# Mixing the first two prompt tiles as one pair, with the single tile moved to the end

### What does this kernel compute?

```python
a = RMSNorm(h); z = a @ w_in
h += concat(gated_delta_net(z), forgetting_attention(z)) @ w_out      # "mixing"; both carry state from tile to tile
# PEER: 16384 one-neuron experts, 8 heads, two key sets of 128, top 16 of each and of their sums
q = (RMSNorm(h) @ w_q).reshape(T, 8, 2, 128)
s = einsum('thcd,cnd->thcn', q, keys);  sv, si = top_k(s, 16)
cand = sv[:, :, 0, :, None] + sv[:, :, 1, None, :];  cv, ci = top_k(cand, 16)
e = i1 * 128 + i2;  gate = softmax(cv)                  # 128 experts for each token
act = einsum('thkd,td->thk', u_tab[e], xb)              # U rows: 1024 floats for each token and expert
h += einsum('thk,thkd->td', gate * gelu(act), v_tab[e]) # V rows: the same size
h += (p @ w_ple_proj) * sigmoid(RMSNorm(h) @ w_ple_gate)
y = RMSNorm(h)
```

### What was edited?

The sample becomes tile 3, and the groups become (0, 1), (2, 3), (4, 5), (6, 7), (8): the pair of prompt tiles 0 and 1 is mixed first, the last prompt tile (tile 8) alone at the end. Group g is now mixed in steps 2g and 2g+1. The special first step falls away; step 1 has a plan of its own, in which the experts of lane a (tile 0) are chosen head by head ahead of lane b's, and 64 of its U rows are gathered in the last 32 slots, while VectorE finishes lane b's choice. The other 64 follow in step 2. All V rows of tile 0 are in steps 3 and 4, as for any other tile. The sums for lane a's indices get a work space of their own (eq_first). Waits that named a step's parity or group are renumbered.

```diff
-SAMPLE = 2
+SAMPLE = 3
 COUNT = TILES + 1
-GROUPS = [(0,), (1, 2), (3, 4), (5, 6), (7, 8)]
+GROUPS = [(0, 1), (2, 3), (4, 5), (6, 7), (8,)]
+EARLY = 64
...
+def plan_lead():
+
+    plan = [[name for name in own if name not in ("rows", "wq0")] for own in plan_pair()[SLOTS:SLOTS + 36]]
+    lag = {1: 0, 2: 1, 4: 2, 5: 3}
     for j in range(HP):
-        plan += [f"wq{j}", f"scores{j}", f"halves{j}"] + ([f"pairs{j // 2}"] if j % 2 else [])
-    return [plan + ["load_x"] + ["pick_gate.a"] * 7]
+        plan += [[f"wq{j}"], [f"scores{j}"], [f"half{j}.a"]]
+        if j % 2:
+            plan[-1].append(f"couple{j // 2}.a")
+        if j in lag:
+            plan[-1].append(f"half{lag[j]}.b")
+    plan += [["load_x"]] + [["pick_gate.a"]] * 7
+    rest = [f"half{j}.b" for j in range(4, HP)] + [f"couple{n}.b" for n in range(HP // 2)] + ["pick_gate.b"] * 7
+    late = [[] for _ in range(EARLY // 2)]
+    late[0].append("rows")
+    for n, name in enumerate(rest):
+        late[n * len(late) // len(rest)].append(name)
+    return plan + late
...
-PLANS = [plan_first()]
-for _s in range(1, STEPS):
-    PLANS.append(plan_pair()[0:SLOTS] if _s % 2 else plan_pair()[SLOTS:])
+PLANS = []
+for _s in range(STEPS):
+    PLANS.append(plan_lead() if _s == 1 else plan_pair()[SLOTS:] if _s % 2 else plan_pair()[0:SLOTS])
...
 def weighed_in(s):
-    return 0 if s == 2 else within(s - 3) if s >= 4 else None
+    return within(s - 3)
...
 def u_tile(s):
-    return 0 if s == 1 else within(s - 2) if s >= 3 else None
+    return 0 if s == 1 else within(s - 2)
...
 def group_in(s):
-    g = (s + 1) // 2
+    g = s // 2
     return g if g < len(GROUPS) else None
...
+    _all, _front, _back = range(HEAD, SLOTS), range(HEAD, 32), range(32, SLOTS)
+    _t = u_tile(_s)
+    if _t is not None:
+        _us = [("u", _t, j) for j in range(u_picks(_t))]
+        if _s == 1:
+            _placed += spread(_us[:EARLY], range(len(_step) - EARLY // 2, len(_step)), 2)
+        elif _s == 2:
+            _placed += spread(_us[EARLY:], _all)
+        elif _s % 2 and len(_us) == PICKS:
+            _placed += spread(_us[:84], _front) + spread(_us[84:], _back)
+        else:
+            _placed += spread(_us, _all)
```

More of the change, by code:

```diff
@@ L251, in plan_pair @@
     return plan
[L254 to L274, removed]
-    for j in range(HP):
-        plan += [f"wq{j}", f"scores{j}", f"halves{j}"] + ([f"pairs{j // 2}"] if j % 2 else [])
-    return [plan + ["load_x"] + ["pick_gate.a"] * 7]
@@ L280 @@
 STEPS = COUNT + 4
-PLANS = [plan_first()]
-for _s in range(1, STEPS):
-    PLANS.append(plan_pair()[0:SLOTS] if _s % 2 else plan_pair()[SLOTS:])
+PLANS = []
+for _s in range(STEPS):
+    PLANS.append(plan_lead() if _s == 1 else plan_pair()[SLOTS:] if _s % 2 else plan_pair()[0:SLOTS])
+BASE = [sum(len(own) for own in PLANS[:_s]) for _s in range(STEPS)]
 TAIL_STAGES = {"tail_load", "tail_norm", "tail_fin", "h2_sum", *TAIL_PIECES}
@@ L303, in group_in @@
 def group_in(s):
-    g = (s + 1) // 2
+    g = s // 2
     return g if g < len(GROUPS) else None
 def weighed_at(i):
-    return 2 if i == 0 else i + 3
+    return i + 3
 def tail_at(i):
@@ L342 @@
     _placed = []
[L343 to L366, removed]
+    _all, _front, _back = range(HEAD, SLOTS), range(HEAD, 32), range(32, SLOTS)
[10 more added lines that the diff above has]
+            _placed += spread(_us, _all)
+    _t = within(_s - 3)
+    if _t is not None:
+        _n = rows_of(_t)
+        _vs = [("v", _t, j) for j in range(_n)]
+        if _t == SAMPLE:
+            _placed += spread(_vs, _all, 2)
+        elif _s % 2:
+            _placed += spread(_vs[:28], _front, 2) + spread(_vs[28:_n - OVER], _back, 2)
+        else:
+            _placed += spread(_vs[:_n - OVER], _all, 2)
+    _t = within(_s - 4)
+    if _t is not None and _t != SAMPLE:
+        _placed += spread([("v", _t, j) for j in range(P - OVER, P)], range(HEAD), 2)
     for _slot, _e in _placed:
@@ L370 @@
 NUMBER = {e: n for n, e in enumerate(e for _step in GATHERS for own in _step for e in own)}
-V_SLOT = {e: SLOTS * _s + _k for _s, _step in enumerate(GATHERS) for _k, own in enumerate(_step) for e in own
+V_SLOT = {e: BASE[_s] + _k for _s, _step in enumerate(GATHERS) for _k, own in enumerate(_step) for e in own
           if e[0] == "v"}
@@ L499, in build @@
         eq = part(0, 2048, a=HP)
-        eq2 = part(8, 2048, a=HP)
+        eq_other = part(8, 2048, a=HP)
+        eq_first = part(38, 2048, a=HP)
         tT = part(38, 1024, a=DK)
@@ L825, in tail_load @@
                     if g is not None:
-                        own = GROUPS[g] if tail_at(i) % 2 == 0 else GROUPS[g - 1]
+                        own = GROUPS[g] if tail_at(i) % 2 else GROUPS[g - 1]
                         act.wait_ge(*till("p_tr", own[-1]))
@@ L1017, in x_again @@
                         act.wait_ge(*till("s_mm", GROUPS[g][-1]))
-                    elif g >= 2:
+                    elif g >= 1:
                         act.wait_ge(*till("xn_loaded", GROUPS[g - 1][-1]))
@@ L1130, in weigh @@
                     pe.wait_ge(*till("w_ready", i))
-                    if s % 2 == 0 and g is not None:
+                    if s % 2 and g is not None:
                         pe.wait_ge(*till("aux_ready", GROUPS[g][-1]))
-                    elif s % 2 and s // 2 < len(GROUPS):
-                        pe.wait_ge(*till("sc_out", s // 2))
+                    elif s % 2 == 0 and s // 2 <= len(GROUPS):
+                        pe.wait_ge(*till("sc_out", s // 2 - 1))
                     if tail_tile(s - 1) is not None:
@@ L1146, in tail_norm @@
                         pe.wait_ge(*till("tT_ready", i - 1))
-                    if s % 2 == 0 and g is not None:
+                    if s % 2 and g is not None:
                         pe.wait_ge(*till("kst_ready", GROUPS[g][-1]))
-                    elif s % 2 and s // 2 < len(GROUPS):
-                        pe.wait_ge(*till("idxT_ready", GROUPS[s // 2][-1]))
+                    elif s % 2 == 0 and s // 2 <= len(GROUPS):
+                        pe.wait_ge(*till("idxT_ready", GROUPS[s // 2 - 1][-1]))
                     pe.wait_ge(*till("p_loaded", i))
@@ L1206, in turn_conv @@
                     elif g >= 1:
-                        s = 2 * g - 1
+                        s = 2 * g
                         pe.wait_ge(*till("idxT_ready", i - 1))
@@ L1333, in fox_o @@
                         pe.wait_ge(*till("o_out", i, h))
-                    elif LANE_OF[i] == 1 and weighed_in(2 * GROUP_OF[i]) is not None:
-                        pe.wait_ge(*till("wT_ready", weighed_in(2 * GROUP_OF[i])))
+                    elif LANE_OF[i] == 1 and weighed_in(2 * GROUP_OF[i] + 1) is not None:
+                        pe.wait_ge(*till("wT_ready", weighed_in(2 * GROUP_OF[i] + 1)))
                     for n, own in enumerate(chunks_of(i)):
@@ L1359, in mix_a @@
                         pe.wait_ge(*till("mt_ready", i + 1))
+                    elif LANE_OF[i] == 0:
+                        pe.wait_ge(*till("kst_ready", i))
                     else:
@@ L1370, in store_keys @@
                 def store_keys(i):
-                    g = GROUP_OF[i]
-                    if len(GROUPS[g]) == 2 and LANE_OF[i] == 0:
+                    if LANE_OF[i] == 0:
                         pe.wait_ge(*till("s_red", i))
@@ L1396, in norm_ffn @@
                         pe.wait_ge(*till("kst_ready", GROUPS[g][-1]))
-                        if tail_tile(2 * g) is not None:
-                            pe.wait_ge(*till("tT_ready", tail_tile(2 * g)))
+                        if tail_tile(2 * g + 1) is not None:
+                            pe.wait_ge(*till("tT_ready", tail_tile(2 * g + 1)))
                     transpose8(xp[:, LANE_OF[i], :], P, S["xn_tr"])
@@ L1841, in pick_halves, with pick_half, pick_couple, pairs_of @@
                            for l in range(len(GROUPS[g])) for m in (2 * h, 2 * h + 1)], KEYS)
+                def pick_half(i, h):
+                    v.wait_ge(*till("sc_out", GROUP_OF[i], h + 1))
+                    top16([(sc[:, LANE_OF[i], m, :], sv[:, LANE_OF[i], m, :], si[:, LANE_OF[i], m, :])
+                           for m in (2 * h, 2 * h + 1)], KEYS)
+                def pick_couple(i, n):
+                    pairs_of([(LANE_OF[i], h) for h in (2 * n, 2 * n + 1)])
                 def pick_pairs(g, n):
-                    sets = [(l, h) for l in range(len(GROUPS[g])) for h in (2 * n, 2 * n + 1)]
+                    pairs_of([(l, h) for l in range(len(GROUPS[g])) for h in (2 * n, 2 * n + 1)])
+                def pairs_of(sets):
                     for m, (l, h) in enumerate(sets):
@@ L1851, in pick_gate @@
                 def pick_gate(i):
-                    l = LANE_OF[i]
+                    l, eq2 = LANE_OF[i], eq_first if i == 0 else eq_other
                     g3 = gate[i % 3][:].rearrange("p (h k) -> p h k", h=HP)
@@ L1940, in _ @@
```

(4 more changed lines are left out.)

### What does the profiler show before the change?

The page is one execution under the profiler, slowest core; times in us unless marked ns, Lnnn a source line. Parts: engine busy times, 40 slices in busy tenths (PEclk is TensorE's granted clock), DMA queues, the critical chain, the costliest instruction groups (busy, mean ns, idle before and its releaser), DMA issues.

```text
span 3898.8 us, 38488 instructions
## 1 busy us (share of the span) xinstructions
PE 2558.4 (66%) x13285; PEld 1588.0 (41%) x13285; DVE 2493.4 (64%) x6192; ACT 545.8 (14%) x1038; POOL 2082.4 (53%) x2206
## 2 busy tenths in 40 slices
PE   5756857848868948977685689786664443234566
PEld 4655745626645605755352365454440100010122
DVE  3368782787775887699779565787496455663201
ACT  1211211111222101322110122120100000000000
POOL 0005432245655466576646655766357677766763
PEclk9777969968989958988786799898785655566676
DMA  4249868669999999998999999999999999999997
GB/s 137 69 146 346 325 232 192 233 248 358 410 330 384 386 366 419 404 396 348 408 402 370 407 408 395 415 358 384 322 373 393 420 420 420 420 406 386 397 416 285
DMA packets 400817, 1357.89 MB, mean 348 GB/s; under 512 B 65968, under 2 KB 69104, under 8 KB 400624
## 3 DMA queue, kind: packets, MB, share of 16 engines
q0 software_dynamic: 313344, 1140.99, 75.6%
q1 hardware_dynamic: 76256, 186.80, 13.3%
q10 hardware_dynamic: 11024, 27.63, 1.9%
HBM read 1341.03 MB, written 13.97 MB: 348 GB/s over the span
## 4 chain that ended last, share of the span: by engine, by line
PE 18%; DMA 14%; POOL 12%; DVE 9%; issue 6%; SPq 1%; ACT 0%; DVEq 0%
DMA ring<-peer_v,idxT 13%; POOL ring L774 12%; PE ybank L1440 5%; PE abank L1120 4%; PE abank L1105 3%; DVE ring L1926 3%; PE bbank L1324 1%; PE bbank L1325 1%; SPq L730 1%; DMA ring<-peer_u,idx 1%; DVE arena L1835 1%; DVE arena L1827 1%; DVE arena L1829 1%; PE bbank L1351 1%; SPq L734 1%
## 5 line engine op out<-in xcount | busy, mean ns | idle before, releaser
L1926 DVE CUSTOM_DVE_ANT_0 ring<-ring,xn 128x1024 f32<-128x1024 f32 x1088 | 1295.7, 1218 | 494.2 <-DMA ring<-peer_u,idx 489.5
L774 POOL DMA_INDIRECT ring<-peer_u,idx x1088 | 1035.2, 951 | 1006.5 <-DVE gate L1902 283.4
L774 POOL DMA_INDIRECT ring<-peer_v,idxT x1088 | 1038.4, 954 | 760.3 <-PE ybank L1440 291.2
L1440 PE MATMUL ybank<-ring,vst 128*32 128x512 f32 x4352 | 795.9, 823 | 907.2 <-DMA ring<-peer_v,idxT 874.8
L1440 PEld LDWEIGHTS ybank<-ring,vst 128*32 128x32 f32 x4352 | 116.4, 125 | 1360.5 <-issue 1354.6
L1105 PE MATMUL abank<-aT,wring 128*128 128x256 f32 (+1 forms) x2880 | 607.8, 373 | 5.3 <-DVE aT L1491 2.9
L1105 PEld LDWEIGHTS abank<-aT,wring 128*128 128x128 f32 x2880 | 521.9, 200 | 120.6 <-issue 49.0
L1120 PE MATMUL abank<-wring,aT 128*128 128x256 f32 x1152 | 269.1, 394 | 0.8 <-issue 0.8
L1120 PEld LDWEIGHTS abank<-wring,aT 128*128 128x128 f32 x1152 | 225.6, 198 | 55.8 <-issue 24.2
L1120 PE MATMUL abank<-wring,arena 128*128 128x256 f32 (+1 forms) x576 | 162.0, 444 | 33.0 <-DMA wring<-w_pieces 31.6
L1120 PEld LDWEIGHTS abank<-wring,arena 128*128 128x128 f32 (+1 forms) x576 | 124.8, 223 | 84.4 <-issue 56.8
(11 more groups left out here) (282 smaller groups left out, 2772.4 us busy)
## 6 DMA issues: line engine op xcount, KB each, us to landing
wring<-w_pieces SPq DMA_DIRECT2D x350, 512.0 KB, 6.9
ring<-peer_u,idx POOLq DMA_INDIRECT x1088, 8.4
ring<-peer_v,idxT POOLq DMA_INDIRECT x1088, 7.9
xp<-x_prompt ACTq DMA_DIRECT2D x8, 512.0 KB, 6.6
h_rows<-xp ACTq DMA_DIRECT2D x8, 512.0 KB, 8.1
h<-h_rows ACTq DMA_DIRECT2D x8, 512.0 KB, 6.6
out_y_prompt<-h ACTq DMA_DIRECT2D x8, 512.0 KB, 7.0
an<-x_prompt ACTq DMA_DIRECT2D x7, 512.0 KB, 6.7
```

Of the source, the lines that this page charges most:

```text
L774: pool.indirect_dma_start(out=ring[:, r, :], out_offset=None, in_=t["peer_" + kind], in_offset=bass.IndirectOffsetOnAxis(ap=where, axis=0) ...
L1440: last = pe.matmul(YB[g][at_row:at_row + QUAD, :], vst[:, slot, j, :], ring[:, r, 512 * g:512 * g + 512], start=(n // q == 0), stop=(n // ...
L1926: v.tensor_tensor_reduce(out=ring[:, r, :], in0=ring[:, r, :], in1=XN[:], scale=1.0, scalar=0.0, op0=ALU.mult, op1=ALU.add, accum_out=dots ...
```

### How long did it take before?

| | |
|---|---|
| median of 3 runs | 3879.49 us (3878.35 to 3895.08) |
| profiled execution | 3900.46 us, span 3898.8 us |
| PE busy / DVE busy / POOL busy | 66% / 64% / 53% of the span |
| DMA moved | 1357.89 MB, mean 348 GB/s |
| of it gathers | 313344 packets, 1140.99 MB, 75.6% of the 16 engines' span |

### What happened to the run time?

The edit cost 3.6% of the run time.

| | before | after |
|---|---|---|
| median | 3879.27 us (3878.35 to 3895.08) | 4024.55 us (4015.55 to 4029.06) |
| ratio | 1 | 1.0356, 95% interval 1.0336 to 1.0377 |
| span of the profiled execution | 3898.8 us | 4027.1 us |

The change makes the kernel 3.6% slower, 145 us by the medians and 128 us between the two profiled spans. (The profiled execution of before lay 21 us above its median, that of after close to its own, so the traces show 128 and not 145 us.)

What follows compares the result with a forecast made beforehand. DMA engines bound the kernel from 870 us on, so bytes moved before that stretch count. 166 us for 65 MB missing, less 35 and 27 us, net +104 us, less a little for the last group: 3975 us, range 3880 to 4050.

Steps and rivals of the forecast that it cites:

- The pair delays the first gather by 168 us, to 462 us: Start of the run: TensorE needs 343 us for a pair, 175 for a lone tile; first gather moves from 294 us.
- 64 early dots and lane b's choice end step 1 near 600 us, step 2 ends at 835: Steps 1 and 2: dots at 1.2 us each, lane b's choice some 55 us of VectorE, then step 2 about 235 us.
- 65 MB less by then, 166 us: By the end of step 2: 100 fewer gathers (52 MB) and 13 MB less weights, at 391 GB/s.
- 35 us back from the earlier start: Full DMA stretch: it begins at 835 us instead of 870 us, which gives back 35 us.
- 27 us back because steps 3 and 4 carry 256 gathers each and would run at 391 instead of 373 GB/s: Steps 3 and 4: more gathers may lift the DMA pace over 583 us, giving 27 us back.
- A little less for a last group with one tile: End of the run: the last group holds one tile, a little less than net +104 us, giving 3975 us.
- It ends faster if the pair runs much better without gathers (first gather at 420 us) and the full steps hold 410 GB/s: Faster case: step 2 over by 720 us, 410 GB/s to the end, about 3830 us; chance of faster 0.17.

### Why was the prediction right, and what it mis-sized?

The prediction said slower, 3975 us within 3880 to 4050; measured were 4024.6 us, 145 us above before.

The main cause is the one it named. From about 850 us on the DMA engines are busy 0.99 of the time at 387 to 388 GB/s in both kernels, so the end is set by the bytes already moved when that stretch begins: 185 MB by 870 us before, 124 MB by 844 us after. 61 MB at 388 GB/s are 157 us, less 26 us of earlier start: 131 us, against 128 us between the two traces. By the Trainium skill, page "Perfetto Trace Analysis", section "Roofline", a core that is active alone is bounded by its 16 DMA engines at about 435 GB/s; this trace agrees as far as it goes, since no slice of the page moves more than 420 GB/s.

Point by point:

- *The pair delays the first gather by 168 us, to 462 us* (from the pair's TensorE time in the old steps 1 and 2, less that of the V rows, against that of the lone tile). Measured: 469.8 us. The time is right, in part by luck: TensorE's own time up to there rose by 143 us (174.5 to 317.4 us) and not by 168, and its idle time, which the sum left out, by 32 us (119.5 to 151.6 us).
- *64 early dots and lane b's choice end step 1 near 600 us, step 2 ends at 835.* Measured: 596 and 844 us. Right: VectorE was busy 121.5 of the 127 us between 469 and 596 us, 73.3 of them with dots.
- *65 MB less by then, 166 us* (128 gathers against 228, and 13 MB of weights). Measured: 61 MB, 157 us. 138 gathers were out, against 227: beside tile 0's 128 U rows ten gathers of step 3 were already out, one for each buffer of the ring. That is 89 fewer, 47 MB, and leaves some 14 MB for the weights.
- *35 us back from the earlier start.* 26 us, since step 2 ended 9 us later than forecast.
- *27 us back because steps 3 and 4 carry 256 gathers each and would run at 391 instead of 373 GB/s.* This term failed. The first 583 us of the full stretch ran at 379 GB/s, 3.5 MB more than before, 9 us; and the whole of it was no faster than before (388 against 387). More gathers in the queue did not raise the pace. 157 - 26 = 131 us, taken at the pace of the whole rest, already leaves nothing for it: the traces show 128 us.
- *A little less for a last group with one tile* (8 us, from 3983 to 3975 us, without a working). The 3 us between 131 and 128 are all that the traces leave for this term and the one before it together.
- *It ends faster if the pair runs much better without gathers (first gather at 420 us) and the full steps hold 410 GB/s.* Neither came: 469.8 us and 388 GB/s.

The 17 us between 128 and the 145 us of the medians lie in the choice of the profiled executions (that of before was 21 us above its median, that of after 4), not in a term.

What the prediction did not see: it took the early U rows as given and did not price them against leaving them out. With the pair first but all 128 U rows of tile 0 in step 2 and no choice ahead, the kernel took 3956.3 us, 68 us less than the changed one. So about half of the loss is the late start of a pair-first order, and the other half the part that was to soften it. The reason is in the order of VectorE's list: the 64 dots (1.2 us each) stand between the stages of lane b's choice of experts, the next group's mixing waits for that choice, and TensorE stood still for 115.7 us. The same rows placed under the next group's in-projections cost nearly nothing: step 2 lasts 258 us with 64 rows or none of them left and 273 us with 128. Sixteen early rows instead of 64 gave 3958.0 us, 128 gave 4073.4 us: 16 cost no time in the end, but only because that kernel's full stretch ran faster (391 GB/s, against 387 with none).

That the order of tiles itself (the lone tile last, the sample's stores later) slows the rest is not borne out. With the old order and only the rows of tile 0 moved to later steps, the kernel took 4000.0 us, 3.0% above before. In the five pair-first kernels (0, 16, 64 and 128 early rows, and one with fixed rows gathered from the start) the time from step 3 to the end stayed within 3159 to 3187 us, while the start of step 3 moved between 770 and 909 us. And the full stretch ran at 387 to 391 GB/s in these five, and at 387 and 392 in the two with the old order. What stays open is that spread of the pace, worth 28 us among the five and some 35 us between the other two.

### What carries over to other kernels?

When one resource is saturated for most of the run, a change of order ahead of that stretch is priced by the bytes it has moved when the stretch begins, divided by the stretch's own rate, as long as that rate stays the same. Here it varied between 387 and 392 GB/s without a known cause, so such a price was good to some 30 us. A small first piece that lets the saturated resource start early was worth more here than a full pair: mixing one tile alone had the gathers leave at 294 instead of 470 us. And before work is pulled ahead to fill an idle engine, look at what its consumer (here VectorE, in list order) must do next for others: 64 rows pulled ahead, with the choice of experts lane by lane that they needed, saved 15 us in the next step and delayed that step by 89, of which 64 dots at 1.2 us are 77.

### What did the runs show of the hardware?

Indirect gathers of half a megabyte left GpSimd every 1.24 us (0.94 us busy and 0.30 us between) where nothing held them back, less than the 1.56 us for each gather that the full stretch took (3183 us for 2038 gathers, the weights included). GpSimd was therefore not the bound there; the DMA engines, busy 0.99 of it, were.

With 128 gathers at fixed indices, and their dots, running under the first mixing (298 and 340 GB/s in the first two slices) the pair's last scores came 36 us later (477 instead of 441 us). The traces put most of it down to VectorE: up to the last scores TensorE waited 98.5 us for VectorE's results instead of 68.5, and in neither kernel does its list of waits there have one for a weight transfer, although the DMA engines were busy 0.86 and 0.89 of those two slices. TensorE's own work up to there took 7 us more (323.9 against 317.0 us).
